# Three edits to an eight-core hybrid encoder kernel: order of the first steps, order of the passage between two layers, and borrowed PSUM banks for the gates

**Profile.** The page is one execution under the profiler, slowest core; times in us unless marked ns, Lnnn a source line. Parts: engine busy times, 40 slices in busy tenths (PEclk is TensorE's granted clock), DMA queues, the critical chain, the costliest instruction groups (busy, mean ns, idle before and its releaser), DMA issues.

```text
span 904.7 us, 13657 instructions; the slowest of 8 cores (879.6 to 904.7 us)
## 1 busy us (share of the span) xinstructions
PE 637.8 (71%) x3777; PEld 332.9 (37%) x3777; DVE 613.6 (68%) x1090; ACT 544.1 (60%) x820; POOL 514.7 (57%) x515
## 2 busy tenths in 40 slices
PE   0325465655657689999999675277888898889855
PEld 0112232222324344444445331134445454445432
DVE  2345878788788978786979734128877868868843
ACT  4335786777858676757576543116667676576440
POOL 1114878888787978575858821015454545545451
PEclk9967887887779978878889887779999999999977
DMA  7576935762441515252333313934356566654221
GB/s 151 117 86 175 175 93 141 142 137 69 106 114 39 151 54 146 94 132 93 109 126 83 108 47 102 165 98 93 95 127 131 118 122 113 123 124 81 83 65 39
DMA packets 128800, 98.74 MB, mean 109 GB/s; under 512 B 102367, under 2 KB 110455, under 8 KB 128727
## 3 DMA queue, kind: packets, MB, share of 16 engines
q1 hardware_dynamic: 119223, 87.91, 39.6%
q0 software_dynamic: 9504, 9.96, 7.5%
HBM read 64.67 MB, written 18.19 MB: 92 GB/s over the span
## 4 chain that ended last, share of the span: by engine, by line
PE 23%; issue 20%; ACT 17%; POOL 16%; DVE 11%; DMA 10%; SPq 2%; DVEq 0%; ACTq 0%; POOLq 0%
PE PW L550 6%; PE XP L506 4%; PE PG L536 4%; POOL TI L1016 4%; POOL PTT L1006 4%; DMA WinX<-w_in_a 3%; POOL A L1023 3%; ACT PE L619 3%; PE P L433 3%; ACT A L703 2%; POOL XCb L1034 2%; DMA QNT<-QN 2%; ACT XNK L568 2%; POOL WinB L1069 1%; PE GR L519 1%
## 5 line engine op out<-in xcount | busy, mean ns | idle before, releaser
L1006 POOL TENSOR_TENSOR PTT<-PE,EAB 128x1024 bf16<-128x1024 f32 x68 | 145.2, 2136 | 147.2 <-ACT PE L619 147.1
L506 PE MATMUL XP<-XNT,WinX 128*128 128x387 bf16 (+1 forms) x704 | 159.2, 381 | 32.4 <-DMA XNT<-XNK 31.4
L903 DVE SCALAR_TENSOR_TENSOR TI<-XP,PVT,TI 128x384 f32<-128x384 f32 (+1 forms) x264 | 154.1, 592 | 8.9 <-ACT TI L668 7.7
L519 PE MATMUL GR<-XCb,WG 128*128 128x384 bf16 (+1 forms) x176 | 50.3, 373 | 124.0 <-POOL XCb L1034 104.4
L1034 POOL CAST XCb<-TI 128x384 bf16<-128x384 f32 (+1 forms) x88 | 74.6, 847 | 110.2 <-DVE TI L903 110.0
L619 ACT ACTIVATE PE<-PS,MNEG 128x1024 f32<-128x1024 f32 x68 | 75.2, 1106 | 102.8 <-PE PS L404 102.8
L426 PE MATMUL P<-WinB,XNT 128*128 128x512 bf16 x544 | 126.9, 382 | 5.7 <-DVE XS L823 5.2
L932 DVE TENSOR_TENSOR_SCAN TI<-LA,HC,TI 128x384 f32<-128x384 f32 (+1 forms) x88 | 115.0, 1306 | 3.6 <-POOL TI L1016 3.5
L1016 POOL TENSOR_TENSOR TI<-A,TI 128x384 f32<-128x384 f32 (+1 forms) x88 | 103.4, 1174 | 24.6 <-ACT A L703 24.4
L506 PEld LDWEIGHTS XP<-XNT,WinX 128*128 128x128 bf16 x704 | 78.8, 113 | 103.8 <-issue 67.8
L668 ACT ACTIVATE TI<-XP,PVT 128x384 f32<-128x384 f32 (+1 forms) x88 | 58.2, 661 | 89.2 <-PE XP L506 76.9
(11 more groups left out here) (124 smaller groups left out, 1112.7 us busy)
## 6 DMA issues: line engine op xcount, KB each, us to landing
XS<-xt SPq DMA_DIRECT2D x32, 512.0 KB, 4.2
x1d<-XR SPq DMA_DIRECT2D x18, 512.0 KB, 2.7
XR<-xt SPq DMA_DIRECT2D x17, 512.0 KB, 3.8
BST<-w_in_b SPq DMA_DIRECT2D x16, 512.0 KB, 5.5
XS<-x1d SPq DMA_DIRECT2D x9, 512.0 KB, 4.5
X<-x1d SPq DMA_DIRECT2D x9, 512.0 KB, 5.0
yp<-XS SPq DMA_DIRECT2D x8, 512.0 KB, 2.9
yp<-X SPq DMA_DIRECT2D x8, 512.0 KB, 3.0
```

The costliest lines, as they stand in the source:

```text
L506: ins = e.matmul(XP[s % NXP][:, 0:n + 3], WinX[:, kc, c * 128:(c + 1) * 128], XNT[k % 2][:, kc, X0 - 3:X0 + n], start=(kc == 0), stop=(kc ...
L903: e.scalar_tensor_tensor(TI[:, g % NTI, 0:n], XP[g % NXP][:, t:t + n], PVT[:, 8 * t + cg:8 * t + cg + 1], TI[:, g % NTI, 0:n], ALU.mult, A ...
L1006: e.tensor_tensor(PTT[st % 2][:, :].rearrange("p (b j q) -> p b j q", b=2, j=4), PX[st % 2][:, :].rearrange("p (b j q) -> p b j q", b=2, j=4),
```

**Starting point.**

| what | value |
|---|---|
| runs (three): median, lowest, highest | 905.7, 903.64, 906.55 us |
| profiled execution, its own time | 905.7 us |
| span of core 1, the slowest, in that execution | 904.7 us |
| spans of cores 0 to 7 | 899.7, 904.7, 885.2, 901.6, 879.6, 893.6, 892.9, 891.0 us |
| busy share of core 1: PE, PEld, DVE, ACT, POOL | 71, 37, 68, 60, 57% |

**Reference program.**

```
def a_layer(x, ...):
    u = rms_norm(x, norm_g) @ w_in
    xb, gate = u[..., :1024], u[..., 1024:]
    xc, conv_new = causal_conv(xb, conv_hist, conv_w, conv_b)   # 4 taps
    h, h_last = rglru(xc, h0, wa, ba, wx, bx, lam)
    return x + (h * silu(gate)) @ w_out, conv_new, h_last

def rglru(x, h0, ...):
    r, i = sigmoid(x @ wa + ba), sigmoid(x @ wx + bx)           # 4 diagonal blocks of 256
    a = exp(8 * r * log_sigmoid(lam))
    b = sqrt(1 - a*a) * (i * x)
    h[t] = a[t] * h[t-1] + b[t]                                 # float32, along time

# layer B, for each tile of 128 tokens
k, v = rms_norm(x) @ w_kv        # 2 kv heads of 64; the keys normalised
q, gate = rms_norm(x) @ w_in_b   # 16 heads of 64; the queries normalised
p = exp(q @ k - slope * dist - m) / (sum + exp(sink - m))
x = x + ((p @ v) * silu(gate)) @ w_out_b
```

**Patch.** It has four parts.

1. **First steps.** ScalarE's exponentials for EAB, with their wait for DISTM, move behind the exponential of SMALL, the three squares and their root. The seven small instructions on constants move on VectorE from step 1 to step 24.
2. **Passage, VectorE's queue.** The loads of the cached rows move to SyncE's iteration 3, the products on them to the start of VectorE's iteration 4 and the transpose K2C to SyncE's iteration 5; the products get a tile of their own, KDC, a view of XCb, which GpSimd clears in step 89 when the last gates are through. The scaled queries and keys of tiles 0, 1 and 2 leave VectorE's iterations and stand at the ends of steps 92, 96 and 100. Two transposes of x1 move from SyncE's steps 96 and 101 to 97 and 102.
3. **Passage, WoutB.** Its load becomes eight, one of 128 rows in each of the steps 98 to 105; TensorE waits for all eight in iteration 4, as it did for the one.
4. **Lite steps.** Gates of odd jobs below 40 go to the two banks of PG instead of GR and GI. TensorE then waits for the readers of job j - 2 instead of j - 1.

```diff
-S_TURN = {96: 3, 101: 4}
+S_KQ, S_TURN = {92: 0, 96: 1, 100: 2}, {97: 3, 102: 4}
+S_CST, S_WOB = 24, 98
...
+    KDC = XCb[:, :, :].rearrange("p a b -> p (a b)")[:, 0:512]
...
+    def gate_banks(j):
+        return (PG[0], PG[1]) if j < G0 and j % 2 else (GR, GI)
+
+    def gate_prev(j):
+        return j - 2 if j <= G0 else j - 1
...
-            if f == 0:
+            if f == 3:
+                e.dma_start(out=KOUT[:, :], in_=ck).then_inc(s_ckv, 16)
+                e.dma_start(out=VOUT[:, :], in_=cv).then_inc(s_ckv, 16)
+                e.dma_start(out=sv[0:128 - NS, :], in_=cv[NS:128, :]).then_inc(s_ckv, 16)
+            if f == 5:
                 e.wait_ge(s_kdc, 1)
...
                 if o == 1:
-                    e.wait_ge(s_woutb, 16)
+                    e.wait_ge(s_woutb, 16 * NCH)
...
                 e.wait_ge(s_xcb, 8 * kj + 2 * p + 2)
-                e.wait_ge(s_ea, j)
+                g_r, g_i = gate_banks(j)
+                if gate_prev(j) >= 0:
+                    e.wait_ge(s_ea, gate_prev(j) + 1)
                 for kc in range(2):
-                    ins = e.matmul(GR[:, 0:n], WG[:, 0, 2 * p + kc, (cj % 2) * 128:(cj % 2) * 128 + 128],
+                    ins = e.matmul(g_r[:, 0:n], WG[:, 0, 2 * p + kc, (cj % 2) * 128:(cj % 2) * 128 + 128],
...
         e.wait_ge(s_dset, 4)
+        e.activation(SMALL[:, 8:16], SMALL[:, 0:8], AF.Exp, scale=-1.0)._wait_ge(s_lam, 1).then_inc(s_laexp, 1)
+        ssq(0)
+        ssq(1)
+        ssq(2)
+        root3(0)
         e.wait_ge(s_dist, 16)
...
+        def queries(f):
+            if f >= 2:
+                e.wait_ge(s_qnt[(f - 1) % 3], 16 * ((f + 1) // 3 if (f - 1) % 3 else (f - 1) // 3))
...
+            if i == 4:
+                caches()
...
-            if s == S_PRO:
-                prologue()
             if s in S_AD:
                 iteration(S_AD[s])
+            if s in S_KQ:
+                if S_KQ[s] >= 1:
+                    queries(S_KQ[s])
+                keys(S_KQ[s])
...
+            e.wait_ge(s_i, NG)
+            e.memset(KDC, 0.0).then_inc(s_kdz, 1)
...
-            if s == 98:
+            if S_WOB <= s < S_WOB + NCH:
+                kc = s - S_WOB
                 e.wait_ge(s_scan, NG)
                 e.wait_ge(s_b, NG)
-                e.dma_start(out=WoutB[:, :, :], in_=w_out_b.rearrange("(c p) n -> p c n", p=128)).then_inc(s_woutb, 16)
+                e.dma_start(out=WoutB[:, kc, :], in_=w_out_b[kc * 128:(kc + 1) * 128, :]).then_inc(s_woutb, 16)
```

More of the change, by code:

```diff
@@ L795, in prologue, with keys @@
             e.tensor_copy(VAC[:, :, 0:HD], VOUT[:, :].rearrange("p (k d) -> p k d", k=2))
+        def queries(f):
+            if f >= 2:
+                e.wait_ge(s_qnt[(f - 1) % 3], 16 * ((f + 1) // 3 if (f - 1) % 3 else (f - 1) // 3))
+            e.tensor_tensor(QN[:, :].rearrange("p (h d) -> p h d", d=HD), P0[:, :].rearrange("p (h d) -> p h d", d=HD),
+                            R19[:, 0:16].unsqueeze(2).to_broadcast([128, 16, HD]),
+                            ALU.mult)._wait_ge(s_r19, f + 1).then_inc(s_qn, 1)
+        def keys(f):
+            e.wait_ge(s_kd, f)
+            e.tensor_tensor(KN[:, :].rearrange("p (k d) -> p k d", k=2),
+                            PM[:, 0:128].rearrange("p (k d) -> p k d", k=2),
+                            R19[:, 16:18].unsqueeze(2).to_broadcast([128, 2, HD]),
+                            ALU.mult)._wait_ge(s_r19, f + 1).then_inc(s_kn, 1)
+            if f == 0:
+                e.wait_ge(s_kdz, 1)
+            else:
+                e.wait_ge(s_k2t[(f - 1) % NAH], 16 * ((f - 1) // NAH + 1))
+            e.wait_ge(s_kn, f + 1)
+            for par in range(2):
+                ins = e.tensor_tensor(KD[:, :, par, par * 64:par * 64 + 64],
+                                      KN[:, :].rearrange("p (k d) -> p k d", k=2),
+                                      GKQ[:, :].unsqueeze(1).to_broadcast([128, 2, HD]), ALU.mult)
+            ins.then_inc(s_kd, 1)
+            if f >= NV - 2:
+                e.tensor_tensor(KOUT[:, :].rearrange("p (k d) -> p k d", k=2),
+                                KN[:, :].rearrange("p (k d) -> p k d", k=2),
+                                GK[:, :].unsqueeze(1).to_broadcast([128, 2, HD]), ALU.mult).then_inc(s_kout, 1)
         def iteration(i):
@@ L859, in iteration @@
                 resid(1)
[L860 to L865 removed]
+            if full and i >= 3:
+                queries(f)
             if att:
                 attn(2)
[L868 to L887 removed]
+            if front and i >= 3:
+                keys(f)
             if att:
```

64 lines of the change are left out of this document (13 added, 51 removed).

**Outcome.** New time over old: 0.9635, so faster.

The changed kernel takes 872.98 us (median of four runs, 869.56 to 887.44) against 904.67 before; the ratio is 0.9635 with a 95% interval of 0.9582 to 0.9688. The direction and the range of the prediction held (857 to 882), its likeliest 868 was 5 us too low, and it is put together otherwise than forecast.

The account below looks back on a forecast made before the run. The limit changes by stretch: late first steps, the XCb loop in the lite steps, in-order VectorE starving TensorE in the passage. From 905.7 us, first steps -6.3, passage -31.6, banks 0 give 867.8, say 868; range 857 to 882.

Parts of the forecast that it names:

- First steps, -6.3: Start of the kernel: norms and first gate start 6.2 us earlier with EAB behind the root; -6.3, from -5.5 to -7.5.
- the constants give nothing of their own: First steps: VectorE's 13.79 us wait for constants goes, but WG and WinX set the end, so no gain.
- Two banks, 0: Lite steps, 60 to 250 us: the loop over XCb sets the pace, so removing 12.7 us of LA waits gives 0.
- Passage, VectorE's waits, -35.8: Steps to attention, 505 to 606 us: four VectorE waits and cache products leave, last XR earlier; 35.8 us, bounds 31.3 and 37.
- the clock term (3.57 to 1.89): Passage: without TensorE's long idleness, two slow PW half-tiles of the last six lose 1.68 us each, 3.4 together.
- Passage, given back, 3.5 and 0.7: Attention: X load late under WoutB's pieces in iteration 3, 3.5 us (0 to 7); cache products in iteration 4, 0.7 (0 to 1.5).
- The net passage, -31.6: Passage from steps to attention: -35.8 + 3.5 + 0.7 = -31.6 us, from -36 to -25.
- Rival, late transpose, 0.18: Lite steps: the 13 us wait for an XNK transpose beside WoutA's load moves to core 0 or 1; 881 us, chance 0.18.
- Rival, the stall moves, 0.08: Attention iterations 3 and 4: WoutB's pieces delay X by 7 us and transposes by another 8 or 9; 880, chance 0.08.
- Rival, slower, 0.03: Output projection, iteration 4: WoutB's six late pieces take 16 us each in turn, TensorE stands 66 us; 934, chance 0.03.
- Rival, the banks do what they say: Lite steps: LA waits are on the pace-setting loop, so most of 12.7 us goes; 857 us, chance 0.08.
- The signs: Profile checks; wrong if RS late, lite steps under 187 us, TensorE waits for WoutB, or core 0/1 transpose wait over 10.

Follow-up runs that it names:

- experiment 1: Changed kernel with the load of WoutA in step 23 instead of 20: 866.06 us, ratio to before 0.9557.
- experiment 4: Changed kernel with WoutA in step 23 and the old first steps (EAB ahead of the small exponential, constants in step 1): 870.00 us.
- experiment 2: Changed kernel with WoutA in step 23 and all gates in GR and GI again, one bank for each gate output: 867.07 us.
- experiment 11: Changed kernel with WoutA in step 23, old first steps and one bank for each gate output, so the passage alone: 868.03 us.
- experiment 3: Kernel before the change with the load of WoutA in step 23, nothing else: 897.55 us, ratio to before 0.9919.
- experiment 5: Changed kernel with WoutA in step 23 and WoutB loaded in one piece again, in step 98: 869.00 us.

**Why the prediction was right or wrong.**

- **First steps, -6.3:** right way, mis-sized. Measured -4.2 to -5.5 in the mean and -1.0 to -4.8 in the time (experiments 1 and 4, 2 and 11), and -3.1 in the stretch itself over all profiles, at or below the lower bound of 5.5. The step that failed is "the third, issued at 3.4, took 12.3" and GAIN's 16.2, carried over as constants: both loads were slower, and with them RS is 3.8 earlier on core 1, not 6.2. The loads of WG and WinX then took 1 to 1.6 longer from issue. That the end of this stretch is set by WG and WinX held for the changed kernel. That the constants give nothing of their own isn't shown: no run moves them alone, and in experiment 4 on core 1 WG had landed at 55.60, while the first gate waited until 58.32 for XCb, behind the constants (in the trace before 56.46 and 57.83).
- **Two banks, 0:** right, with its mechanism. The waits for LA went, and XCb's grew.
- **Passage, VectorE's waits, -35.8:** 104.5 to 72.3 is 32.2 in the mean over cores, 106.7 to 71.8 is 34.9 on core 1, for which it was worked out. Three of the four waits went and 2.81 of the fourth is left (about 5 forecast), and the clock term (3.57 to 1.89) is in the rows.
- **Passage, given back, 3.5 and 0.7:** 17.6 to 21.1 is 3.5 in the profile after; with WoutA in step 23 it was 4.4 to 5.4, and 4.03 and 6.4 were the waits for X. The products on the cached keys don't show: 5th PTT to end is 279.4 and 279.9 before, 278.1 to 279.1 behind the change. The net passage, -31.6, measured -27.6 to -30.0 in the mean and -28.0 to -29.5 in the time (experiment 3 against 4 and 11), and -24.5 to -28.7 in the two stretches of the table.
- **Rival, late transpose, 0.18:** it happened, on four cores of eight, and I had given it too little. Its price of 13 on a core was about right, but not as an addition to 868: the longest core of before was long for another reason, which I took into the base. TensorE on core 1 from 370 to 430 us, before and after (the clock is the third number from the end):

```profile
...
370.00:430.00 60.00, 57.24 (x262) 28.30 (x261) 45.03 (x72) 43.82 (x73) 37.95 (x50) 0.79 0.35 103
...
```

```profile
...
370.00:430.00 60.00, 53.90 (x295) 28.80 (x294) 51.55 (x82) 47.46 (x80) 45.38 (x57) 0.97 0.41 120
...
```

  With a granted clock of 0.79 of full speed in that stretch, where it is 0.97 after, core 1 took 131.0 + 131.0 us for the full steps from job 40 to 87, where cores 2 and 7 took 125.6 + 121.8; after, core 1 took 127.1 + 122.0. So a loss of 13 went that the change has no part in (the kernel before with WoutA in step 23 has at most 253.9 from job 40 to 87 on any core, not 262.0), and a late transpose of 12 came. That the two cancelled on the core the sum was made for was luck. With WoutA in step 23 the two kernels are 32.8 apart in the time and 33.1 in the mean, where the terms say 37.9: the first steps were 1 to 3 too large, the passage 2 to 7.
- **Rival, the stall moves, 0.08:** in part. ScalarE waits for the X load; the transposes of K and QNT in iteration 3 don't hold anything up (on core 1 they landed within 7.3 of their issue). The Trainium skill (DMA: Bandwidth & Descriptors, section Queues, rings and completion order) states that each DMA engine takes turns between queues by the packet. The traces agree: on core 1 the transpose of the second query tile took 19.1 under a whole WoutB (experiment 5) and 9.9 under two pieces, and pieces elsewhere delay the X load (7.8 instead of 3.9) or a store of XR (8.3 instead of 2.9).
- **Rival, slower, 0.03:** excluded. The six pieces landed 1.0 to 2.8 us apart on core 1, not 16.
- **Rival, the banks do what they say:** excluded by experiment 2.
- **The signs:** of those named for being wrong two came, RS still late in part (21.27, not near 19) and a wait of over 10 us for a transpose near 170 on core 1 (11.26). Of the others, the first gate was forecast near 51.5 and came at 54.56, the last XR 42 earlier and came 37.1 earlier on core 1, and VectorE's longest wait in the passage is 6.47, not under 6.

What stays open: why on some executions the cores of a die have a lower clock in the full steps, with 125 to 131 us where others take 122 to 126; what decides on which cores the transpose is late; how the gain of the first steps splits between EAB and the constants, and why it is smaller at job 8 than at the fifth XP in the first profiles.
